# Feed-forward products of a decoder step in seven half-width products instead of eight

## The chip, the cores and the metric

The kernel runs on one core of a Trainium2 chip. The metric is device time in microseconds (us). Before the change the median of three runs is 1128.19 us (1126.08 to 1129.17). TensorE does the matrix products, VectorE (DVE in the profile), ScalarE (ACT) and GpSimd (POOL) the elementwise work, and SyncE (SP) issues most of the transfers. All data are float32, and TensorE handles a float32 product in two passes: where the program has one product, the profile counts two MATMUL and two LDWEIGHTS (weight load) records. "Pass" below means one such record.

## The reference

One step of a two-layer decoder over 256 prompt tokens and 8 x 4 sample tokens, 288 token columns in all. Layer 0 mixes tokens with an S5 state-space layer, layer 1 with sparse attention; both have attention into a memory beside it and an output projection. Each layer ends in a SwiGLU feed-forward block between two RMS norms, and only that block changes:

```python
D_MODEL = 1024
D_FF = 2816          # 22 tiles of 128
def swiglu_ffn(x, w_in, w_out):
    g, u = jnp.split(x @ w_in, 2, axis=-1)
    return (jax.nn.silu(g) * u) @ w_out
...
xp = xp + rmsnorm(swiglu_ffn(rmsnorm(xp, norm_ffn_pre[i]), w_ffn_in[i], w_ffn_out[i]), norm_ffn_post[i])
```

## The kernel before

Activations stand transposed: 128 features on the partitions and 288 token columns (`T`) in the free dimension. `X` is the residual, `Hn` the normed input (8 tiles), `HD` the hidden activations (22 tiles), `Z` scratch. Weights stream through three SBUF slots of 1 MB (`SLOTS`, tile name "slabs"); a slot is loaded again by SP when TensorE has released it.

The input half of the feed-forward block (`channel_mixer` on each engine, matmuls on L742) has 22 slabs. A slab holds the gate tile and the up tile of one hidden tile, each 8 products deep: 16 products, 32 passes of 288 columns. The first two slabs are interleaved over k, so that TensorE can start when the first tile of the norm is ready. Then a product with a matrix of ones (L483) sums the squares for the norm, whose root (ACT, L1231) and reciprocal (DVE, L1651) give `RST`. For each slab DVE scales the gate tile from its PSUM bank (L1690), ACT applies SiLU (L1307), GpSimd multiplies by `RST` (L1552), and DVE multiplies by the up tile from PSUM into `HD` (L1695).

The output half (L782) has 8 output tiles of 22 products each, from 16 slabs of 704 KB. ACT squares and scales every output tile (L1300, L1301), DVE adds the squares (L1643), and after the last tile come the sum by L483, root, reciprocal and the residual update (L1663, L1666). ACT makes the normed input from the updated residual (L1240).

Each engine runs its own instructions in the order in which the program wrote them; semaphores order them across engines. In layer 0, sixteen left-over passes of another product (L714) stand between the output projection and the feed-forward block, and after it comes the memory projection of layer 1 (L535), which needs nothing from it.

## Time and profile before

| | before |
|---|---|
| median of three runs | 1128.19 us |
| span of the profiled execution, first to last instruction | 1124.5 us |
| outside that span, by the median | 3.7 us |
| PE busy | 1070.4 us (95%) |
| DVE, ACT, POOL busy | 355.9, 201.5, 219.9 us |
| passes of the input half (L742) | 1408, 343.7 us busy |
| passes of the output half (L782) | 704, 171.2 us busy |

The profile is of one execution; no separate device time stands beside its span, so differences are worked out in the span and carried to the median. PE is the matrix product, PEld the weight load that runs beside it. Busy shares are averages over stages with different limits. The chain of waits goes back from the last instruction to what released it, and its pieces in order of time show which engine sets the pace in which stretch.

### The profile page before, as it was taken

The numbers are of one execution on the slowest core, as the hardware profiler recorded it, in microseconds if no ns is written. First come the engines' busy times: TensorE is split into PE (matmuls) and PEld (weight loads), VectorE is DVE, ScalarE is ACT, GpSimd is POOL, SyncE is SP. The second block draws the span as 40 slices with busy tenths as digits, with TensorE's granted clock in tenths as the row PEclk, the third lists the DMA queues.
The fourth block names the chain that finished last, engine by engine and source line by source line (L and its number), as shares of the span: only waits on it lengthen the run. The fifth ranks groups of instructions, "written<-read, shape, count | busy, mean of one in ns | idle before, by whom it ended". The sixth has DMA issues, their size and how long they took to land.

```text
span 1124.5 us, 16389 instructions
## 1 busy us (share of the span) xinstructions
PE 1070.4 (95%) x6364; PEld 785.5 (70%) x6364; DVE 355.9 (32%) x851; ACT 201.5 (18%) x497; POOL 219.9 (20%) x261
## 2 busy tenths in 40 slices
PE   7899999999999999999999999897698999999996
PEld 5666666666777777777776767555676777777774
DVE  4728777632141111110004224777004211110002
ACT  3321000002231000010013122476013100001000
POOL 0606766651001110100000004253000101010000
PEclk9999999999999999999999999999799999999998
DMA  8917443330434565575443326487541433433431
GB/s 329 367 41 265 131 137 113 113 113 1 158 112 163 212 242 213 216 317 211 133 165 117 112 76 191 142 275 312 235 170 48 177 128 135 149 118 114 138 129 68
DMA packets 48410, 185.15 MB, mean 165 GB/s; under 512 B 6866, under 2 KB 28627, under 8 KB 36947
## 3 DMA queue, kind: packets, MB, share of 16 engines
q1 hardware_dynamic: 43538, 158.99, 40.4%
q0 software_dynamic: 4224, 18.88, 4.7%
q10 hardware_dynamic: 576, 6.29, 1.5%
q8 instruction: 50, 0.82, 0.3%
q14 instruction: 22, 0.17, 0.1%
HBM read 180.36 MB, written 10.02 MB: 169 GB/s over the span
## 4 chain that ended last, share of the span: by engine, by line
PE 91%; DVE 4%; DMA 2%; issue 2%; ACT 1%; POOL 0%; DVEq 0%; SPq 0%; POOLq 0%
PE banks L742 31%; PE banks L508 15%; PE banks L782 15%; PE banks L714 15%; PE banks L535 2%; PE banks L1131 2%; PE banks L683 1%; DMA arena<-in_slcv,value_rows 1%; PE banks L1083 1%; PE banks L581 1%; PE banks L1051 1%; PE banks L696 1%; PE banks L1040 1%; PE banks L876 1%; PE banks L483 1%
## 5 line engine op out<-in xcount | busy, mean ns | idle before, releaser
L742 PE MATMUL banks<-normed,slabs 128*128 128x288 f32 x1408 | 343.7, 407 | 4.6 <-ACT normed L1240 4.6
L742 PEld LDWEIGHTS banks<-normed,slabs 128*128 128x128 f32 x1408 | 268.4, 191 | 79.5 <-issue 5.0
L782 PE MATMUL banks<-hidden,slabs 128*128 128x288 f32 x704 | 171.2, 406 | 1.4 <-issue 1.4
L714 PE MATMUL banks<-arena,phase 128*128 128x384 f32 x512 | 170.6, 490 | 0.0
L782 PEld LDWEIGHTS banks<-hidden,slabs 128*128 128x128 f32 x704 | 133.6, 190 | 39.0 <-issue 2.3
L714 PEld LDWEIGHTS banks<-arena,phase 128*128 128x128 f32 x512 | 95.6, 190 | 63.3 <-issue 0.2
L1552 POOL TENSOR_TENSOR projected<-projected,rstd 128x288 f32<-128x288 f32 x44 | 34.9, 794 | 439.7 <-ACT projected L1307 439.7
L508 PE MATMUL banks<-normed,slabs 128*128 128x288 f32 (+1 forms) x416 | 107.7, 411 | 1.2 <-ACT normed L1240 1.2
L508 PEld LDWEIGHTS banks<-normed,slabs 128*128 128x128 f32 (+1 forms) x416 | 75.5, 187 | 26.2 <-ACT normed L1240 3.2
L1643 DVE TENSOR_TENSOR normed<-normed 128x288 f32<-128x288 f32 x24 | 11.0, 458 | 197.2 <-ACT normed L1300 197.2
L1307 ACT ACTIVATE projected<-projected 128x288 f32<-128x288 f32 x44 | 19.5, 442 | 281.1 <-DVE projected L1690 281.1
L1695 DVE TENSOR_TENSOR hidden<-projected,banks 128x288 f32<-128x288 f32 x44 | 20.0, 454 | 138.8 <-PE banks L742 130.1
L508 PE MATMUL banks<-mixed,slabs 128*128 128x288 f32 x256 | 62.5, 406 | 1.5 <-DVE mixed L2129 1.5
L1690 DVE TENSOR_TENSOR projected<-banks,rstd 128x288 f32<-128x288 f32 x44 | 20.1, 457 | 127.8 <-PE banks L742 127.7
L508 PEld LDWEIGHTS banks<-mixed,slabs 128*128 128x128 f32 x256 | 48.6, 190 | 14.9 <-issue 1.6
L1300 ACT ACTIVATE normed<-banks 128x288 f32<-128x288 f32 x32 | 13.2, 411 | 243.9 <-PE banks L782 164.2
L407 POOL DMA_DIRECT2D arena<-in_slck x64 | 33.9, 530 | 96.1 <-PE banks L614 56.5
L535 PE MATMUL banks<-slabs,mixed 128*128 128x256 f32 x128 | 30.8, 404 | 7.7 <-DMA slabs<-in_w 7.7
L1593 POOL TENSOR_TENSOR phase_small<-normed,phase 128x512 f32<-128x512 f32 (+1 forms) x15 | 17.1, 1141 | 90.5 <-DVE normed L1843 61.4
L1651 DVE RECIPROCAL rstd<-rstd 128x288 f32<-128x288 f32 x8 | 15.6, 1953 | 59.9 <-ACT rstd L1231 59.9
L535 PEld LDWEIGHTS banks<-slabs,mixed 128*128 128x128 f32 x128 | 26.1, 205 | 11.8 <-DMA slabs<-in_w 7.7
L1842 DVE TENSOR_TENSOR_SCAN normed<-projected,normed 128x512 f32<-128x512 f32 (+1 forms) x15 | 25.6, 1704 | 0.5
(305 smaller groups left out, 1035.8 us busy)
## 6 DMA issues: line engine op xcount, KB each, us to landing
slabs<-in_wfi SPq DMA_DIRECT2D x44, 1024.0 KB, 4.9
slabs<-in_w SPq DMA_DIRECT2D x24, 1024.0 KB, 4.9
arena<-in_cmp SPq DMA_DIRECT2D x128, 192.0 KB, 2.8
slabs<-in_wfo SPq DMA_DIRECT2D x32, 704.0 KB, 4.1
arena<-in_slck POOLq DMA_DIRECT2D x64, 96.0 KB, 3.3
arena<-in_slck SPq DMA_DIRECT2D x64, 96.0 KB, 3.5
out_win_old<-in_winold SPq DMA_DIRECT2D x8, 762.0 KB, 6.3
arena<-in_wink SPq DMA_DIRECT2D x4, 768.0 KB, 5.7
```

Of the source, the lines that this page charges most:

```text
L407: eng.dma_start(AR[lo:lo + 64, a:a + 384], page(slck_in, r)).then_inc(kpage_loaded[c % 2][parity], 16)
L508: ins = nc.tensor.matmul(BK[b][0:n_out, 0:T], wt[:, k, c * P:c * P + n_out], rhs[:, k, :], start=(k == 0), stop=(k == kc - 1))
L535: ins = nc.tensor.matmul(BK[b][:, 0:256], MEMT[:, k, t * P:t * P + P], wt[:, k, :], start=(k == 0), stop=(k == KC - 1))
L714: ins = nc.tensor.matmul(out.rearrange("p h (g s) -> p h g s", s=8), W1S[:, c, a, j, :], PG[b % 2][:, :, c * 8 + j, :, :].rearrange("p g h ...
L742: return nc.tensor.matmul(BK[2 * (u % SLOTS) + c][:, 0:T], wt[:, k, c * P:c * P + P], Hn[:, k, :], start=(k == 0), stop=(k == KC - 1), ski ...
L782: ins = nc.tensor.matmul(BK[b][:, 0:T], wt[:, k, :], HD[:, 11 * kh + k, :], start=(kh + k == 0), stop=(kh * 11 + k == 21))
L1131: ins = nc.tensor.matmul(BK[6 + f][32 * q:32 * q + 32, c:c + n], probs[:, 48 * b + a:48 * b + a + 32], values(b)[:, c:c + n], start=first ...
L1307: A(z, z, ACT.Silu).then_inc(silu_done, 1)
L1552: tt(z, z, RST[:, :], ALU.mult).then_inc(up_done, 1)
L1690: banks.give(tt(z, BK[2 * (u % SLOTS)][:, 0:T], RST[:, :], ALU.mult), key)
L1695: banks.give(tt(HD[:, u, :], z, BK[2 * (u % SLOTS) + 1][:, 0:T], ALU.mult), up)
L1842: ch.tick(V.tensor_tensor_scan(w[:, 0:nn], d0, w[:, 0:nn], 0.0, ALU.mult, ALU.add))
```

## The change

Each two by two group of weight tiles, times two operand tiles, used to be four products of 288 columns. It becomes seven products of 144 columns (`TH2`): the two operand tiles are cut into left and right halves of the tokens, and Winograd's form of Strassen's scheme is used. The table names a weight side, an operand side, and the PSUM bank and slot in which it is summed:

```diff
+RAW = {"A22": 0, "A11": 1, "A21": 2, "A12": 3}
+SUMS = {"S1": 0, "R3": 1, "R2": 2, "S4": 3}
+PRODUCTS = {1: ("A11", "B11", "A", 0), 2: ("A12", "B21", "A", 1), 6: ("R2", "N2", "A", 2), 5: ("S1", "T1", "B", 0),
+            7: ("R3", "N3", "B", 1), 3: ("S4", "B22", "C", 0), 4: ("A22", "N4", "C", 1)}
+ORDER = (1, 2, 4, 6, 5, 7, 3)
-FI, FO = FC, 2 * KC
+FI, FO = FC, FC // 2
```

The input half keeps 22 slabs, each now 4 groups deep: 28 half-width products. The output half is 4 output pairs of 11 groups from 11 slabs of 1 MB: 28 half-width products for each slab too. In `ORDER` three products need no weight sum; the fourth in turn (number 6) waits for the slab's four sums.

DVE makes three weight sums for each slab (`weight_sums`: one instruction of 2 x 512 columns, one of 512), GpSimd the fourth (`last_weight_sum`, 512), into one of two buffers. GpSimd makes the operand sums, four instructions of 144 columns for each pair of tiles, and now also the whole product with the hidden gate. ACT copies the first product out of PSUM, and DVE puts the quadrants together from three banks:

```diff
+            def operand_sums(tiles, sums, j, done, each):
+                b11, b12 = tiles[:, 2 * j, 0:TH2], tiles[:, 2 * j, TH2:T]
+                b21, b22 = tiles[:, 2 * j + 1, 0:TH2], tiles[:, 2 * j + 1, TH2:T]
...
+                for at_, (out, x, y, op) in enumerate(((t1, b12, b11, ALU.subtract), (n2, b22, t1, ALU.add),
+                                                       (b12, b22, b12, ALU.add), (n4, b21, n2, ALU.subtract))):
...
             def channel_mixer(l):
+                for at_ in range(2):
+                    last_weight_sum(l, at_)
+                for j in range(4):
+                    pool.wait_ge(h_done, 8 * (2 * l + 1) + 2 * j + 2)
+                    operand_sums(Hn, BSUM, j, bsum_done, [l])
                 for u in range(FI):
+                    if u:
+                        last_weight_sum(l, u + 1)
+                    pool.wait_ge(gate_done, FI * l + u + 1)
+                    gate, up = GB[u % 5][:, 0:T], GB[u % 5][:, T:2 * T]
+                    ch.step(tt(up, up, RST[:, :], ALU.mult))
                     pool.wait_ge(silu_done, FI * l + u + 1)
-                    z = Z[:, 8 + u % SLOTS, :]
-                    tt(z, z, RST[:, :], ALU.mult).then_inc(up_done, 1)
...
+                    tt(HD[:, u, :], gate, up, ALU.mult).then_inc(hd_done, 1)
+                    if u % 2:
+                        pool.wait_ge(hd_done, FI * l + u + 1)
+                        operand_sums(HD, HSUM, u // 2, hsum_done, None)
+                for s in range(1, FO):
+                    last_weight_sum(l, FI + s)
...
+            def combine(name, l, g, dst):
...
+                dve.wait_ge(p1_copied, count)
+                banks.give(tt(outer, twice(q[1]), pair(bank["A"][:, TH2:3 * TH2]), ALU.add), key["A"])
+                banks.wait_given(dve, key["A"])
+                banks.take(dve, key["B"])
+                ch.step(tt(pair(dst[:, TH2:3 * TH2]), twice(q[3]), pair(bank["B"][:, 0:T]), ALU.add))
+                banks.give(tt(q[3], q[2], bank["B"][:, 0:TH2], ALU.add), key["B"])
+                banks.wait_given(dve, key["B"])
+                banks.take(dve, key["C"])
+                return tt(dst[:, TH2:3 * TH2], dst[:, TH2:3 * TH2], bank["C"][:, 0:T], ALU.add)
...
             def channel_mixer(l):
...
+                norm = 4 * l + 2
+                sum_squares(norm, Z[:, 9, :], [Z[:, 9 + k, :] for k in range(1, KC)])
+                fi_combined(l, 0)
+                weight_sums(l, 2)
+                inverse_root(norm)
+                gate_scaled(l, 0)
+                fi_combined(l, 1)
+                gate_scaled(l, 1)
+                for u in range(2, FI):
+                    weight_sums(l, u + 1)
+                    fi_combined(l, u)
+                    gate_scaled(l, u)
```

The output tiles are no longer squared by ACT from PSUM as they come, but from the combined tile, after DVE's last instruction for a pair. Some loads of layer 1 (`wink`, `SLCD`, half of the memory values) move behind the feed-forward block of layer 0, since their place holds the hidden sums or weight sums meanwhile.

On GpSimd, at the start of layer 0's feed-forward block, there was one wait and 22 equal instructions (`projected` is `Z`, `phase` holds the weight sums, `arena` the hidden sums). Before:

```order
L1604 COPY params<-phase_small 128x64
L1552 TENSOR_TENSOR projected<-projected,rstd 128x288 [waits silu_done] x22
L1534 MEMSET hidden 128x1024 [waits bank1_full]
```

and after, from the last two operand sums of the normed input on:

```order
L1628 TENSOR_TENSOR normed<-normed 128x144 [waits operand_sums_done]
L1628 TENSOR_TENSOR projected<-normed,projected 128x144 [waits operand_sums_done]
L1655 TENSOR_TENSOR projected<-projected,rstd 128x288 [waits gate_scaled,operand_sums_done]
L1659 TENSOR_TENSOR hidden<-projected 128x288 [waits mem_kv_stored,silu_done,pool_steps]
L1642 TENSOR_TENSOR phase<-slabs,phase 128x512 [waits third_weight_sum_done]
L1655 TENSOR_TENSOR projected<-projected,rstd 128x288 [waits gate_scaled]
L1659 TENSOR_TENSOR hidden<-projected 128x288 [waits silu_done,pool_steps]
L1628 TENSOR_TENSOR arena<-hidden 128x144 [waits hidden_made]
```

The first L1642 here makes the fourth sum for the third slab, and it stands behind the first slab's L1655 and L1659.

On DVE, in the same place, each slab had two instructions. Before:

```order
L1651 RECIPROCAL rstd<-rstd 128x288 [waits bank7_free]
L1690 TENSOR_TENSOR projected<-banks,rstd 128x288 [waits bank0_full,rstd_done]
L1695 TENSOR_TENSOR hidden<-projected,banks 128x288 [waits silu_scaled,mem_kv_stored,bank1_full]
L1690 TENSOR_TENSOR projected<-banks,rstd 128x288 [waits bank2_full]
L1695 TENSOR_TENSOR hidden<-projected,banks 128x288 [waits silu_scaled,bank3_full]
```

Now, from the scaling of the first gate on, seven for each slab:

```order
L1836 TENSOR_TENSOR projected<-projected,rstd 128x288 [waits bank2_free,rstd_done]
L1803 TENSOR_TENSOR projected<-projected,banks 128x2x144 [waits first_product_copied]
L1806 TENSOR_TENSOR projected<-projected,banks 128x288 [waits bank4_full,bank3_free]
L1807 TENSOR_TENSOR projected<-projected,banks 128x144 [waits dve_steps]
L1810 TENSOR_TENSOR projected<-projected,banks 128x288 [waits bank5_full,bank4_free]
L1836 TENSOR_TENSOR projected<-projected,rstd 128x288 [waits bank5_free]
L1789 TENSOR_TENSOR phase<-slabs 128x1024 [waits slab1_loaded,bank5_full]
L1791 TENSOR_TENSOR phase<-slabs,phase 128x512 [waits dve_steps]
```

The weight sums (L1789, L1791) of a slab stand between the gate of the slab two before it and the combining of the slab before it. On TensorE the third slab has one wait inside it, ahead of product 6 (`phase` on the weight side):

```order
L768 MATMUL banks<-normed,slabs 128x144 [waits bank1_free,bank2_free,bank0_free,slab0_loaded]
L768 MATMUL banks<-normed,slabs 128x144 x7
L768 MATMUL banks<-projected,slabs 128x144 x4
L768 MATMUL banks<-projected,phase 128x144 [waits weight_sums_done]
L768 MATMUL banks<-projected,phase 128x144 x7
L768 MATMUL banks<-normed,phase 128x144 x8
```

The slab thus begins with 12 products that need banks and the slab, and goes on with 16 that need GpSimd's sum too.

## Rows read from the trace of the kernel before

**Rows 1.** The page: busy time by engine, and the chain by engine.

```profile
PE 1070.4 (95%) x6364; PEld 785.5 (70%) x6364; DVE 355.9 (32%) x851; ACT 201.5 (18%) x497; POOL 219.9 (20%) x261
...
PE 91%; DVE 4%; DMA 2%; issue 2%; ACT 1%; POOL 0%; DVEq 0%; SPq 0%; POOLq 0%
```

**Rows 2.** The chain in order of time: start us, us, engine, line, passes.

```profile
330.24 15.52 PE banks L742 x64
346.24 155.20 PE banks L742 x640
502.14 85.60 PE banks L782 x352
589.00 13.83 PE banks L535 x64
...
852.89 17.28 PE banks L742 x64
870.66 155.20 PE banks L742 x640
1026.56 85.60 PE banks L782 x352
```

**Rows 3.** Groups by line and shape on TensorE: busy us, mean ns.

```profile
L742 PE MATMUL banks<-normed,slabs 128*128 128x288 f32 x1408 | 343.7, 407 | 4.6 <-ACT normed L1240 4.6
...
L734 PE MATMUL banks<-params,phase_small 128*127 128x64 f32 x48 | 6.2, 265 | 0.0
...
L1015 PE MATMUL banks<-cst,projected 128*128 128x128 f32 x12 | 1.5, 275 | 0.7 <-DVE projected L1707 0.7
...
L742 PEld LDWEIGHTS banks<-normed,slabs 128*128 128x128 f32 x1408 | 268.4, 191 | 79.5 <-issue 5.0
```

**Rows 4.** The same by line and shape on DVE.

```profile
L1663 DVE TENSOR_TENSOR projected<-projected,rstd 128x288 f32<-128x288 f32 x32 | 14.1, 450 | 0.1
...
L1731 DVE TENSOR_TENSOR phase<-phase 128x1536 f32<-128x1536 f32 x1 | 1.8, 1757 | 0.0
```

**Rows 5.** The same on POOL.

```profile
L1552 POOL TENSOR_TENSOR projected<-projected,rstd 128x288 f32<-128x288 f32 x44 | 34.9, 794 | 439.7 <-ACT projected L1307 439.7
...
L1563 POOL TENSOR_TENSOR mixed<-phase,params 128x512 f32<-128x512 f32 x8 | 9.4, 1169 | 0.6
...
L1569 POOL TENSOR_TENSOR phase_small<-mixed 128x128 f32<-128x128 f32 x2 | 1.1, 554 | 0.2
```

**Rows 6.** The timeline in the S5 stage, DVE beside POOL: start us, us.

```profile
195.07 1.26 POOL L1598 TENSOR_TENSOR phase_small<-phase_small,mixed 128x512 f32<-128x512 f32 x1
195.14 1.29 DVE L1839 TENSOR_TENSOR normed<-normed,stats 128x8 f32<-128x8 f32 x2
196.29 1.27 POOL L1599 TENSOR_TENSOR phase_small<-phase_small,mixed 128x512 f32<-128x512 f32 x1
196.47 2.18 DVE L1842 TENSOR_TENSOR_SCAN normed<-projected,normed 128x512 f32<-128x512 f32 x1
197.64 1.03 POOL L1609 TENSOR_TENSOR s_small<-phase_small,stats 128x16 f32<-128x16 f32 x1
```

**Rows 7.** The timeline at the start of the feed-forward block, layer 0.

```profile
327.63 0.83 DVE L1663 TENSOR_TENSOR projected<-projected,rstd 128x288 f32<-128x288 f32 x2
...
329.64 0.52 ACT L1240 ACTIVATE normed<-residual,params 128x288 f32<-128x288 f32 x1
...
345.59 0.65 PE L483 MATMUL banks<-projected,cst 128*128 128x288 f32 x2
...
346.28 0.50 ACT L1231 ACTIVATE rstd<-banks,cst 128x288 f32<-128x288 f32 x1 [11.23 <-PE banks L483]
...
346.81 1.95 DVE L1651 RECIPROCAL rstd<-rstd 128x288 f32<-128x288 f32 x1 [9.87 <-ACT rstd L1231]
```

**Rows 8.** The timeline there in layer 1, and after its last output tile.

```profile
852.88 0.52 ACT L1240 ACTIVATE normed<-residual,params 128x288 f32<-128x288 f32 x1
...
1112.20 0.41 ACT L1300 ACTIVATE normed<-banks 128x288 f32<-128x288 f32 x1 [9.87 <-PE banks L782]
```

**Rows 9.** DMA issues: KB each, median us to landing.

```profile
slabs<-in_wfi SPq DMA_DIRECT2D x44, 1024.0 KB, 4.9
```

More of the change, by code:

```diff
@@ L461, in trunk_kernel, with slab @@
             n += FO
+        def slab(n):
+            return W[:, n % SLOTS if n < FIRST["out", 1] else (n + 2) % SLOTS, :]
         block = ctx.enter_context(nc.Block())
@@ L736, in compress_v, with bank_group, product @@
                 banks.filled(ins, ("cv", b))
+            def bank_group(name, l, g):
+                for at_, part in enumerate("ABC"):
+                    banks.fill(pe, (name, l, g, part), 3 * (g % 2) + at_)
+            def product(name, l, g, x, n, i, operands, sums, begun, last):
+                w, v, part, slot = PRODUCTS[x]
+                key = (name, l, g, part)
+                side = slab(n)[:, 512 * RAW[w] + P * i:512 * RAW[w] + P * i + P] if w in RAW else \
+                    WSUM[sums % 2][:, 512 * SUMS[w] + P * i:512 * SUMS[w] + P * i + P]
+                out = BK[banks.uses[key][0]][:, TH2 * slot:TH2 * slot + TH2]
+                ins = nc.tensor.matmul(out, side, operands[v], start=key not in begun, stop=last, skip_group_check=True)
+                begun.add(key)
+                return ins
@@ new lines, in summed @@
+                def summed(j, units):
+                    for x, at_ in ((5, 1), (6, 2), (7, 3), (4, 4)):
+                        pe.wait_ge(bsum_done, 16 * l + 4 * j + at_)
+                        for u in units:
+                            ins = product("fi", l, u, x, n0 + u, j, operand_views(Hn, BSUM, j), u, begun, j == 3)
+                            if j == 3 and x == 6:
+                                banks.filled(ins, ("fi", l, u, "A"))
+                            if j == 3 and x == 7:
+                                banks.filled(ins, ("fi", l, u, "B"))
+                            if j == 3 and x == 4:
+                                banks.filled(ins, ("fi", l, u, "C"))
@@ L1616, in _ @@
             channel_mixer(0)
-            banks.take(pool, ("fo", 0, KC - 1))
+            banks.take(pool, ("fo", 0, 3, "C"))
             query_blocks(1, 15)
@@ new lines, in gate_scaled, with before_mixer @@
+            def gate_scaled(l, u):
+                banks.wait_given(dve, ("fi", l, u, "C"))
+                gate = GB[u % 5][:, 0:T]
+                tt(gate, gate, RST[:, :], ALU.mult).then_inc(gate_done, 1)
+            def before_mixer(norm):
+                l = norm // 4
+                weight_sums(l, 0)
+                add_squares(norm, range(1, KC - 2))
+                weight_sums(l, 1)
+                add_squares(norm, [KC - 2], last=True)
+                inverse_root(norm)
+                post_norm(norm)
@@ new lines, in add_squares @@
+            def add_squares(norm, tiles, last=False):
+                for j in tiles:
+                    dve.wait_ge(sq_done, 8 * norm + j + 1)
+                    ins = tt(Hn[:, 0, :], Hn[:, 0, :], Hn[:, j, :], ALU.add)
+                    if last and j == tiles[-1]:
+                        ins.then_inc(acc_done, 1)
+                    else:
+                        ch.step(ins)
+            def channel_mixer(l):
+                norm = 4 * l + 2
+                sum_squares(norm, Z[:, 9, :], [Z[:, 9 + k, :] for k in range(1, KC)])
+                fi_combined(l, 0)
+                weight_sums(l, 2)
+                inverse_root(norm)
+                gate_scaled(l, 0)
[5 more added lines that the diff above has]
+                    gate_scaled(l, u)
+                norm = 4 * l + 3
+                for s in range(FO):
+                    if s < FO - 1:
+                        weight_sums(l, FI + s + 1)
+                    for p in [p for p in range(4) if (11 * p + 10) // 4 == s]:
+                        if p == 1:
+                            add_squares(norm, [1])
+                        elif p == 2:
+                            add_squares(norm, [2, 3])
+                        elif p == 3:
+                            add_squares(norm, [4, 5], last=True)
+                        ins = combine("fo", l, p, Z_[:, 576 * p:576 * p + 576])
+                        banks.give(ins, ("fo", l, p, "C"))
+                inverse_root(norm)
+                post_norm(norm)
@@ L2230, in _ @@
             sp.dma_start(U[:, 0:4096], w1p_in).then_inc(w1p_loaded, 16)
[L2231 to L2236 removed]
+            load_stage("fo", 0, FO)
             load_stage("mem", 1, N_MEM_SLAB)
```

230 lines of the change are left out of this document (144 added, 86 removed).

## The prediction

> **What bounds the kernel now.** I read the busy times first: TensorE is busy for 95% of the span, every other engine for 32% or less, and 91% of the chain lies on TensorE [rows 1]. The chain in order of time then shows the feed-forward stretches, which is where the change acts [rows 2]: in each layer 64 passes for the first two slabs, 640 for the other twenty, and 352 of the output half, with nothing between them but the norm's sum. They add up to 15.52 + 155.20 + 17.28 + 155.20 + 2 x 85.60 = 514.4 us, almost half the span. Within 155.20 us a pass takes 242.5 ns. So the kernel gains what TensorE gains here, less what the other engines can't keep up with. DMA is no bound: a slab lands in 4.9 us [rows 9] and will be wanted every 6.9.
>
> **What a half-width pass costs.** The mean of 407 ns in the groups by shape [rows 3] is a latency and overlaps the next pass; the pace is what counts. At 288 columns it is 242.5 ns, at 256 columns 13.83/64 = 216.1 ns [rows 2]. The line through both gives 123.7 ns at 144 columns, and half of 242.5 is 121.3. The danger is the weight load, which is as long as before and stands ahead of each pass: LDWEIGHTS takes 191 ns [rows 3], more than 122. But that too is a latency. Twelve passes of 128 columns with full weight tiles (L1015) are busy for 1.5 us; less the last one's 275 ns that is 1.2/11 = 111 ns for each. Those are transposes, whose loads may be cheaper; the 48 products of only 64 columns with 127 weight columns (L734) take 6.2/48 = 129 ns each, with the tails of every burst in it. So the load's own pace lies under 129. Bounds 121.3 and 129 ns; I take 122.5, near the line, since the 129 has tails in it.
>
> **TensorE's sum.** 22 slabs of 28 products are 1232 passes for each layer, 11 slabs of the output half 616: 3696 in all against 4224. A slab of 56 passes takes 6.86 us (7.76 before). The whole is 3696 x 122.5 ns = 452.8 us, 61.6 us less than the 514.4 if nothing waits. At 129 ns it would be 476.8, 24 us more.
>
> **Do the others keep up inside the loop?** DVE, durations by the line through 450 ns at 288 columns and 1757 at 1536 [rows 4]: weight sums 1.22 + 0.68, combining 3 x 0.45 + 0.30, gate 0.45, together 4.0 us for each slab. GpSimd [rows 5]: fourth sum 1.17, two products of 0.79, and every second slab four sums of 144 columns, which I put at 0.57 each by the nearest row (554 ns at 128): 3.9 us on average. Both are under 6.86. They also hold each other up, though. Two DVE instructions on eight columns, issued just behind a GpSimd one, took 1.29 us, until GpSimd had ended; then a scan of DVE waited for the next GpSimd instruction, and GpSimd's 16 columns took 1.03 us beside the scan [rows 6]. In that stretch it is DVE instructions with both inputs in SBUF that stop. Of mine those are the weight sums and the gate, some 2.2 us for each slab with the hand-over taken out; the combining reads PSUM. Even if all 2.2 delay GpSimd, it needs 3.9 + 2.2 = 6.1 plus hand-offs of some 0.4, under 6.86. Its fourth sum has the whole slab before and 12/28 of its own slab (24 passes, 2.9 us) to be ready. Cost in the loop: nothing, with TensorE's products as the cover, and some 0.4 us for each slab and loop as the margin.
>
> **The start of each block, where they don't.** In layer 0 TensorE is held to 330.24 by other work [rows 2], and the second normed tile is there at 329.64 + 0.52 = 330.16 [rows 7], so needing two tiles costs nothing. From there GpSimd has 16 operand sums to make while DVE still has 10 instructions of the residual update and 7 of the squares. Alternating with DVE (pace 0.38 us: two in 0.83, of which 0.45 is the last's own [rows 7]), each costs 0.57 + 0.38 = 0.95: done at 330.2 + 16 x 0.95 = 345.4. TensorE alone would have ended the first slab (with its 32 passes of the second, 88 passes) at 341.0, so it waits 4.4 us. Without alternation the sums would be ready in time and the wait about 0.3; those are the ends.
> Next the norm's sum, 0.65, to 346.1; 24 passes of the second slab to 349.0; meanwhile root 0.50, copy 0.3 and combining 1.7 free the banks at 348.9. So the third slab starts at 349.1, 2.9 us later than before (346.24). Now DVE's queue is long: weight sums for the third slab until 350.9, the reciprocal 1.95 us, the gate at 353.4. On GpSimd that slab's fourth sum stands behind the first slab's two products: 355.2, then 356.4. TensorE wants it after 24 passes, at 352.0: another 4.4 us (3 to 6, if DVE and GpSimd meet less or more). After that the queues catch up.
> Twenty slabs and 4.4 make 141.6, so the output half starts at 490.7 and not at 502.14: gain 11.4 us. In layer 1 the second tile is there at 852.88 + 0.52 = 853.4 [rows 8]; the same course, with 0.5 us for the slower first passes (17.28 against 15.52 us before), starts the third slab at 872.8 and the output half at 1014.4 instead of 1026.56: gain 12.2.
>
> The Trainium skill (SBUF — State Buffer, section "Who interferes with whom") says that a DVE instruction with two SBUF inputs and a GpSimd one that reads SBUF shut each other out for a whole instruction. By that rule the sum is the one above; without it both starts would be some 4 us shorter.
>
> **The output half and the ends.** 616 passes are 75.5 us against 85.6: gain 10.1 in each layer. After the last pass stand, instead of one square (0.41 [rows 8]), DVE's last combining (0.45), a second square (0.3 more, overlapped) and a third part of the sum: 1.0 us more, which in layer 0 delays the memory projection directly behind it and in layer 1 the end. The update's instruction now multiplies twice: 0.3 at the end. What layer 0's update takes beyond that is covered by the 13.83 us of that projection. The loads moved into layer 1 have tens of us before their use: nothing.
>
> **Sum.** 11.4 + 12.2 + 20.2 - 1.0 - 1.3 = 41.5 us. Span 1124.5 - 41.5 = 1083.0; the median of the runs lies 3.7 above the span, so 1128.2 - 41.5 = 1086.7, rounded to 1087. Own range 1081 to 1096: 122.5 ns is uncertain by 1.2 (4.5 us in 3696 passes), each start by 2.
>
> **Rivals.**
> - *The starts are cheap.* GpSimd gets its turns without alternation, or its short instructions are under 0.5 us. For it: no row shows 144 columns. Against: rows 6. Both first waits fall from 4.4 to about 0.3: 1087 - 8 = 1079.
> - *The weight load sets the pace.* If a load of 128 columns can't follow another in under 129 ns, that is the pace: 1087 + 24 = 1111. For it: L734's 129 and the 191 ns latency. Against: tails, and L1015's 111.
> - *GpSimd and DVE exclude each other wholly, so that they set the pace in the input half* (the slower side). A slab then takes 4.0 + 3.9 + 0.7 of hand-offs = 8.6 us instead of 6.86: 40 slabs x 1.74 = +70, 1157 us, slower than before. It decides as soon as a slab takes over 7.8 us. Against: GpSimd's instruction at 195.07 took the same 1.26 us as the next at 196.29, though the DVE instructions beside them differ [rows 6]. A milder form, a slab at 7.7 us because short GpSimd instructions take 1 us beside DVE, would end at 1087 + 34 = 1121.
>
> **Chances.** Forecast 0.62; cheap starts 0.12; load pace 0.11; milder form 0.06; full exclusion or another such stall 0.09. A change within 0.3% (3.4 us) is about what a measurement here can't tell from none; of the milder form a third comes that near: 0.02. Faster 0.90, same 0.02, slower 0.08. The range from 1076 to 1112 leaves out some 0.15.
>
> **What would show it.** Right: a pace of 122 to 124 ns for the half-width products and no idle time before them from the fourth slab on; two waits of about 4 us at each block's start, the first ended by GpSimd's operand sums, the second by its fourth weight sum; 75 to 76 us for each output half; GpSimd's 144-column instructions at about 0.95 us while the residual is updated. Wrong: a pace near 129, idle time before product 6 in every slab, or GpSimd busy all through the input half with the matmuls waiting for it.

## The result, and the profile after

The changed kernel takes 1083.89 us (median of 4 runs, 1082.10 to 1084.98) beside 1128.26 us for the kernel before (4 runs, 1126.08 to 1129.17). The ratio is 0.9612, 95% interval 0.9598 to 0.9626: faster by 3.9%. The forecast was 1087 us, 3 us above it and inside both ranges. The profiled execution took 1082.1 us with a span of 1080.4 us.

The page of the kernel after, busy time by engine, the chain by engine, and the slabs' transfers:

```profile
PE 1017.5 (94%) x7952; PEld 841.8 (78%) x7952; DVE 573.8 (53%) x1145; ACT 209.5 (19%) x533; POOL 456.2 (42%) x491
...
PE 86%; DVE 6%; DMA 2%; POOL 2%; issue 2%; ACT 1%; DVEq 0%; SPq 0%; POOLq 0%
...
slabs<-in_wfi SPq DMA_DIRECT2D x44, 1024.0 KB, 4.7
```

Against [rows 1] TensorE is busy 53 us less, DVE 218 us and GpSimd 236 us more, and the chain has left TensorE for 5% of the span. The transfers are no slower than in [rows 9]. Where the chain goes stands in its order of time (start us, us, what):

```profile
329.96 4.11 POOL projected L1628
...
348.86 1.96 DVE rstd L1763
353.11 1.23 POOL phase L1642
354.39 211.51 PE banks L768 x1712
...
790.35 32.97 PE banks L526 x128
...
830.01 13.64 PE banks L768 x88
...
853.95 212.58 PE banks L768 x1712
```

These answer to [rows 2]. From 354.39 on, TensorE runs 1712 passes without a gap, 30 slabs and a half through both halves of the block. In 211.51 us that is 123.5 ns a pass; without the slower ones right after the gap it is 122.5. Ahead of it, for 24 us, the chain lies mostly on DVE and GpSimd. That is the start of the block, and most of the rest of this text is about it.

The block's time, from its first product's start to its last one's (read from the start times of the matmul records), and what lies between and behind the two blocks:

| us | before | before, second profile (`e_before`) | after | after, second profile (`e_control`) |
|---|---|---|---|---|
| layer 0 block | 257.27 | 257.27 | 235.36 | 235.33 |
| between the blocks | 265.56 | 266.20 | 264.41 | 265.08 |
| layer 1 block | 258.86 | 260.26 | 236.22 | 235.17 |
| behind it | 12.73 | 12.74 | 14.16 | 14.18 |

The blocks give 21.9 and 22.6 us, the tail takes 1.4. Layer 1's block differs by 1.4 us between the two profiles of the same kernel before: it begins with the granted clock at 0.50, until 856.0 in one and 859.2 in the other. By the second pair it gives 25.1 us. The stretch between the blocks, whose work is the same but for the moved loads, was 264.4 to 267.3 us in the twelve profiles with the new block (265.8 on average), and 265.6 and 266.2 before: what it seems to give in the first pair (1.2 us) lies within that spread.

In the middle of the input half two slabs look like this (the view of busy time in a stretch; time, then busy us and instructions of PE, PEld, DVE, ACT, POOL, granted clock, DMA share, GB/s):

```profile
375.00:388.70 13.70, 13.70 (x114) 13.70 (x113) 8.83 (x15) 1.45 (x5) 10.06 (x11) 1.00 0.62 231
```

TensorE is never idle. GpSimd works 5.03 us for each slab and not 3.9. Its groups by line and shape (busy us, mean ns, idle before) tell why:

```profile
L1642 POOL TENSOR_TENSOR phase<-slabs,phase 128x512 f32<-128x512 f32 x66 | 85.2, 1290 | 209.5 <-DVE phase L1791 209.5
...
L1655 POOL TENSOR_TENSOR projected<-projected,rstd 128x288 f32<-128x288 f32 x44 | 72.6, 1650 | 79.0 <-DVE projected L1836 79.0
...
L1659 POOL TENSOR_TENSOR hidden<-projected 128x288 f32<-128x288 f32 x44 | 48.4, 1100 | 3.5
...
L1628 POOL TENSOR_TENSOR arena<-hidden,arena 128x144 f32<-128x144 f32 x44 | 21.5, 490 | 3.4
```

The products of 288 columns took 794 ns in [rows 5]; beside DVE's weight sums they take 1650 and 1100. The 144 columns, for which there was no row, take 490 ns when nothing stands in their way.

### The profile page after: what moved, and what is told of

It reads as the page before. It is cut to its first block, busy times and chain, and to the rows that moved or that the text cites. A ratio compares the mean times of both kernels' runs of the same rounds, so it can differ in the third digit from the quotient of the medians.

```text
span 1080.4 us, 20363 instructions
## 1 busy us (share of the span) xinstructions
PE 1017.5 (94%) x7952; PEld 841.8 (78%) x7952; DVE 573.8 (53%) x1145; ACT 209.5 (19%) x533; POOL 456.2 (42%) x491
## 4 chain that ended last, share of the span: by engine, by line
PE 86%; DVE 6%; DMA 2%; POOL 2%; issue 2%; ACT 1%; DVEq 0%; SPq 0%; POOLq 0%
PE banks L768 41%; PE banks L526 16%; PE banks L732 15%; PE banks L553 3%; DMA slabs<-in_slcv,value_rows 2%; PE banks L701 1%; DVE rstd L1763 1%; POOL projected L1628 1%; PE banks L1144 1%; PE banks L599 1%; PE banks L714 1%; PE banks L1112 1%; PE banks L1101 1%; PE banks L937 1%; PE banks L501 1%
## 5 line engine op out<-in xcount | busy, mean ns | idle before, releaser
L1642 POOL TENSOR_TENSOR phase<-slabs,phase 128x512 f32<-128x512 f32 x66 | 85.2, 1290 | 209.5 <-DVE phase L1791 209.5
L1789 DVE TENSOR_TENSOR phase<-slabs 128x1024 f32<-128x1024 f32 x66 | 81.6, 1237 | 114.8 <-PE banks L768 64.8
L768 PE MATMUL banks<-projected,phase 128*128 128x144 f32 x704 | 99.3, 293 | 8.7 <-POOL phase L1642 7.9
L1655 POOL TENSOR_TENSOR projected<-projected,rstd 128x288 f32<-128x288 f32 x44 | 72.6, 1650 | 79.0 <-DVE projected L1836 79.0
L768 PE MATMUL banks<-normed,slabs 128*128 128x144 f32 x704 | 97.7, 290 | 5.8 <-ACT normed L1301 5.4
L768 PEld LDWEIGHTS banks<-projected,phase 128*128 128x128 f32 x704 | 93.4, 196 | 9.9 <-POOL phase L1642 8.3
L768 PE MATMUL banks<-normed,phase 128*128 128x144 f32 x704 | 99.4, 289 | 0.1
L768 PEld LDWEIGHTS banks<-normed,slabs 128*128 128x128 f32 x704 | 91.9, 193 | 7.0 <-issue 7.0
L526 PEld LDWEIGHTS banks<-normed,slabs 128*128 128x128 f32 (+1 forms) x416 | 75.5, 187 | 26.2 <-ACT normed L1301 3.2
L768 PEld LDWEIGHTS banks<-normed,phase 128*128 128x128 f32 x704 | 92.6, 193 | 0.4 <-POOL normed L1628 0.3
L1791 DVE TENSOR_TENSOR phase<-slabs,phase 128x512 f32<-128x512 f32 x66 | 65.2, 987 | 2.3
L768 PE MATMUL banks<-projected,slabs 128*128 128x144 f32 x352 | 52.2, 287 | 0.1
```

The costliest lines, as they stand in the source:

```text
L526: ins = nc.tensor.matmul(BK[b][0:n_out, 0:T], wt[:, k, c * P:c * P + n_out], rhs[:, k, :], start=(k == 0), stop=(k == kc - 1))
L768: ins = nc.tensor.matmul(out, side, operands[v], start=key not in begun, stop=last, skip_group_check=True)
L1642: tt(out[:, 1536:2048], slab(n)[:, 1536:2048], out[:, 1024:1536], ALU.subtract).then_inc(wsum_done, 1)
L1655: ch.step(tt(up, up, RST[:, :], ALU.mult))
L1789: ch.step(tt(out[:, 0:1024].rearrange("p (s n) -> p s n", s=2), raw[:, 1024:1536].unsqueeze(1).to_broadcast([P, 2, 512]), raw[:, 0:1024].r ...
L1791: tt(out[:, 1024:1536], raw[:, 512:1024], out[:, 0:512], ALU.subtract).then_inc(r2_done, 1)
```

## The start of the block, read from the timeline

The kernel after, GpSimd, DVE and TensorE from 329.9 us on (start us, us, then the idle time before and who ended it):

```profile
329.96 4.10 POOL L1628 TENSOR_TENSOR projected<-normed 128x144 f32<-128x144 f32 x1 [5.81 <-ACT normed L1301]
334.13 0.59 POOL L1628 TENSOR_TENSOR projected<-normed,projected 128x144 f32<-128x144 f32 x1
...
342.65 0.49 POOL L1628 TENSOR_TENSOR projected<-normed,projected 128x144 f32<-128x144 f32 x1
...
331.79 0.45 DVE L1779 TENSOR_TENSOR residual<-residual,projected 128x288 f32<-128x288 f32 x1
332.15 0.45 DVE L1774 TENSOR_TENSOR projected<-projected,rstd 128x288 f32<-128x288 f32 x1
332.52 0.81 DVE L1779 TENSOR_TENSOR residual<-residual,projected 128x288 f32<-128x288 f32 x2
333.26 4.43 DVE L1755 TENSOR_TENSOR projected<-projected 128x288 f32<-128x288 f32 x7
...
334.11 1.42 PE L768 MATMUL banks<-projected,phase 128*128 128x144 f32 x8 [0.69 <-POOL projected L1628]
```

GpSimd's first sum of 144 columns took 4.10 us. DVE meanwhile keeps its step of 0.37 us from one update instruction to the next (331.79, 332.15, 332.52) and loses nothing. The two engines did not take turns: DVE's unbroken stream kept GpSimd out until the update was over (333.3). Beside the seven additions of squares that follow on DVE (L1755) they do: a sum takes 0.59 us, and both engines go on by one instruction every 0.66 us (in the kernel before these additions follow each other every 0.49). After them a sum takes 0.49, and the sixteenth ends at 343.1.

Then the third slab, first its waits on TensorE's side, then what GpSimd and DVE do meanwhile:

```profile
348.86 1.95 DVE L1763 RECIPROCAL rstd<-rstd 128x288 f32<-128x288 f32 x1
350.84 0.46 DVE L1836 TENSOR_TENSOR projected<-projected,rstd 128x288 f32<-128x288 f32 x1
351.45 0.79 POOL L1655 TENSOR_TENSOR projected<-projected,rstd 128x288 f32<-128x288 f32 x1 [8.31 <-DVE projected L1836]
352.32 0.79 POOL L1659 TENSOR_TENSOR hidden<-projected 128x288 f32<-128x288 f32 x1
353.07 1.26 POOL L1642 TENSOR_TENSOR phase<-slabs,phase 128x512 f32<-128x512 f32 x1
...
359.86 1.26 POOL L1642 TENSOR_TENSOR phase<-slabs,phase 128x512 f32<-128x512 f32 x1
...
354.39 3.74 PE L768 MATMUL banks<-projected,phase 128*128 128x144 f32 x16 [3.98 <-POOL phase L1642]
```

GpSimd stands idle for 8.31 us, released by DVE's gate, which waited for the reciprocal; only then come its two products and the fourth sum. TensorE waits 3.98 us. (The L1642 at 359.86 makes the fourth slab's sum, which TensorE wants at 362.86: it is in time only because the third slab was late.) What follows is not in the forecast. The 16 passes from 354.39 on take until 357.96, 3.57 us instead of 1.96. The granted clock (the third column from the right here, columns as above) shows why:

```profile
350.40:354.30 3.90, 0.01 (x1) 0.00 (x0) 3.04 (x7) 0.62 (x2) 2.78 (x3) 0.97 0.23 95
...
355.00:357.40 2.40, 2.40 (x11) 2.40 (x11) 2.31 (x3) 0.41 (x2) 2.32 (x2) 0.50 0.01 3
357.40:360.00 2.60, 2.60 (x22) 2.60 (x22) 0.84 (x3) 0.00 (x0) 2.29 (x6) 0.98 0.00 0
```

0.50 is the lower of the clock's two levels, 1.2 GHz of 2.4, and it was granted behind 4 us without a product, on an engine that had been busy before. This wait costs 1.6 us beyond itself. In layer 1, behind the same wait, 0.50 lasts from before the first pass (853.95) until 859.3, and costs some 2.7 us; the 1712 passes there take 212.58 us instead of 211.51.

## The experiments

"Wait" is TensorE's, in layer 0 if not said otherwise. Times are medians; a time without interval is that of a single execution.

**1. The kernel after again** (`e_control`).

> The changed kernel itself again, as the measure for the others. Theory: about 1084 us, a ratio of 0.961 to the kernel before. It also tells whether the stretch between the value gather and the output projection of layer 1, which came out 4.6 us shorter in the changed kernel though nothing of it was edited, is chance: if it is chance, it takes between 39 and 44 us here as well, not always 39; if the edit shortened it (another order of slots and loads), it takes 39 again.

1082.05 us (1078.99 to 1083.25), ratio 0.9582 [0.9549, 0.9614]. The intervals of the two measurements touch. The blocks agree within 1.1 us (table above). The stretch ahead of layer 1's output projection is taken up with `e_before`.

**2. The fourth sum ahead of the first slab's products** (`e_sum_first`).

```diff
+                last_weight_sum(l, 2)
                 for u in range(FI):
-                    if u:
+                    if u > 1:
                         last_weight_sum(l, u + 1)
```

> GpSimd makes the fourth weight sum of the third slab ahead of the first slab's two products instead of behind them; nothing else is edited. Theory: the second wait (4.0 us ahead of product 6 of the third slab) is only this order in GpSimd's queue, and the eleven passes at 240 ns behind it are its after-effect. Both go, in both layers: 2 x (4.0 + 1.4) = 11 us less than the control, 1073. Rival: the wait is set by DVE (the reciprocal and the gate stand in its queue), so it stays, and the time is that of the control within 2 us.

1087.12 us (1085.81 to 1089.37), ratio 0.9635 [0.9605, 0.9666]: not a gain but 5 us more than `e_control` beside it (the blocks, 237.6 and 236.2 us, are 2.2 and 1.0 longer; the rest lies between them). The expectation fell. GpSimd and TensorE in this kernel:

```profile
354.64 1.71 POOL L1656 TENSOR_TENSOR projected<-projected,rstd 128x288 f32<-128x288 f32 x1 [1.28 <-DVE projected L1837]
...
359.50 1.35 POOL L1628 TENSOR_TENSOR arena<-hidden,arena 128x144 f32<-128x144 f32 x1
360.81 1.71 POOL L1642 TENSOR_TENSOR phase<-slabs,phase 128x512 f32<-128x512 f32 x1
...
362.57 1.81 PE L768 MATMUL banks<-projected,phase 128*128 128x144 f32 x6 [4.71 <-POOL phase L1642]
```

The third slab no longer waits. The fourth does, for 4.71 us: its sum stands, as before the edit, behind the second slab's product pair and the four sums of hidden columns, which nobody needs before the output half. What has changed is when TensorE wants it: at 357.9, where the third slab's wait had put that off to 362.9 (sum ready at 361.1). The one wait had hidden the other.

**3. Both moved** (`e_order`): the edit of 2, and the sums of hidden columns of two slabs go behind the next slab's fourth sum.

```diff
                     if u > 1:
                         last_weight_sum(l, u + 1)
+                        if u % 2 == 0:
+                            operand_sums(HD, HSUM, u // 2 - 1, hsum_done, None)
...
-                        operand_sums(HD, HSUM, u // 2, hsum_done, None)
+                operand_sums(HD, HSUM, FI // 2 - 1, hsum_done, None)
```

> GpSimd's order again: the fourth weight sum of the third slab ahead of the first slab's products, and from then on the sums of the hidden tiles behind the next slab's fourth weight sum instead of ahead of it. Theory as before: the third slab no longer waits; the fourth slab's sum is ready at the end of the second slab's products, some 1.6 us late instead of 5, too short for the slow passes to follow: 2 x (5.5 - 1.6) = 8 us under the control, 1074. Rival, DVE's queue is what is late: 1082 or more, with the wait in the fourth slab above 4 us.

1073.22 us (1073.06 to 1073.62), ratio 0.9512 [0.9496, 0.9528], 1% below the changed kernel. One wait is left:

```profile
357.24 1.27 POOL L1642 TENSOR_TENSOR phase<-slabs,phase 128x512 f32<-128x512 f32 x1
...
358.56 2.23 PE L768 MATMUL banks<-projected,phase 128*128 128x144 f32 x16 [1.10 <-POOL phase L1642]
```

After this short idle time 16 passes take 2.23 us, as anywhere. The granted clock there was 1.00. The blocks take 231.3 and 230.9 us, 4.1 and 5.3 less than after, though the wait shrinks by 2.9 only: the rest, 1.2 and 2.4 us, is the slow passes that no longer follow it.

**4. DVE makes all four weight sums** (`e_s4_dve`); GpSimd's calls of `last_weight_sum` are left out.

```diff
-                tt(out[:, 1024:1536], raw[:, 512:1024], out[:, 0:512], ALU.subtract).then_inc(r2_done, 1)
+                ch.step(tt(out[:, 1024:1536], raw[:, 512:1024], out[:, 0:512], ALU.subtract))
+                tt(out[:, 1536:2048], raw[:, 1536:2048], out[:, 1024:1536], ALU.subtract).then_inc(wsum_done, 1)
```

> DVE makes the fourth weight sum too, right behind its other three; GpSimd makes none. Since the run with GpSimd's order changed, the theory is that the wait in the third or fourth slab comes of GpSimd's whole queue at the start of a block (products, hidden sums and fourth sum behind one another, with instructions of 0.8 us that take 1.7 beside DVE's weight sums), not of one place in it. Then it goes with the fourth sum: no wait of 4 us in the third or the fourth slab and no passes at 240 ns behind it, 2 x (4.2 + 1.3) = 11 us under the control of 1082, 1071. DVE has the room: 4.0 + 0.7 us of 6.86 for each slab. Rival: DVE's own queue (reciprocal, gate, combining, weight sums) is what is late, and 0.6 us more for each slab makes it later: the wait moves to the fourth slab again and the time is 1082 or more.

1074.69 us (1073.09 to 1075.54), ratio 0.9527 [0.9511, 0.9543]; blocks 231.2 and 230.9. It meets 3 from the other side: with the sum out of GpSimd's queue the same 4 to 5 us of each block go. Two waits under 1 us stay, the longer one:

```profile
358.65 2.23 PE L768 MATMUL banks<-projected,phase 128*128 128x144 f32 x16 [0.76 <-DVE phase L1786]
```

**5. DVE pauses between the steps of the update** (`e_gap`): it waits for its own instruction after each tile's addition, so that there is a moment in which it has nothing in flight.

```diff
                         tt(X[:, k - 1, :], X[:, k - 1, :], Z[:, k - 1, :], ALU.add).then_inc(x_done, 1)
+                        if norm % 4 == 1:
+                            dve.wait_ge(x_done, KC * (norm // 2) + k)
```

> In the residual update ahead of each feed-forward block DVE waits for every second instruction to end before it issues the next. Theory: GpSimd's first operand sum took 4.1 us because DVE's stream of instructions with two SBUF inputs left no gap, and a waiting GpSimd gets in only at a gap; with gaps it takes under 1.4 us, the sums are made between DVE's instructions, and DVE's update takes some 4 us longer instead, so that the whole stays within 3 us of the control. Rival: the first instruction of its kind on GpSimd is slow by itself (or waits for something else), and takes 4.1 us again. Second rival, strict alternation, as the prediction had it: no difference in GpSimd's first instruction between this run and the control, both at 1 us, which the control's trace already speaks against.

1082.55 us. The same two engines at the same place:

```profile
330.63 0.57 POOL L1628 TENSOR_TENSOR projected<-normed 128x144 f32<-128x144 f32 x1 [6.05 <-ACT normed L1301]
331.27 0.59 POOL L1628 TENSOR_TENSOR projected<-normed,projected 128x144 f32<-128x144 f32 x1
...
331.43 0.74 DVE L1779 TENSOR_TENSOR residual<-residual,projected 128x288 f32<-128x288 f32 x1
332.21 0.63 DVE L1774 TENSOR_TENSOR projected<-projected,rstd 128x288 f32<-128x288 f32 x1
```

GpSimd's first sum takes 0.57 us and not 4.10, and DVE's instructions 0.63 to 0.74 and not 0.45. So the 4.10 was a wait for a gap in DVE's stream. The kernel after has its first gap where the additions of squares begin, as each of them waits for the one just before it, which the update's instructions don't: the first ends at 333.71, and GpSimd's sum at 334.06, 0.35 us behind it. Here DVE's instruction ends at 330.84 and GpSimd's at 331.20, the same 0.36 behind. With gaps the engines take turns, as forecast, but at 0.66 us a turn instead of 0.95. The update itself ends 3.5 us later (336.8). Layer 0's block takes 234.4 us (235.4 after), but starts 0.7 later, so that it ends at 565.3 instead of 565.6. The second wait stays at 3.98; TensorE goes on behind it 1.3 us earlier, at 353.1, and loses most of that again, as the granted clock is 0.50 until 358.3 and not 357.5.

**6. No lock** (`e_memset`): DVE fills the weight sums' place with a constant instead of adding, in instructions of the same sizes without SBUF input, which are also shorter (912 and 485 ns where the sums take 1237 and 987). The weight sums are left out.

> DVE fills the places of its three weight sums with a constant (no input is read), so the products are not those of the reference. Theory, that a DVE instruction with two SBUF inputs and a GpSimd instruction shut each other out: GpSimd's product with the up tile (L1655, 1.65 us) and with the gate (L1659, 1.10) go back to 0.79 each, and the whole takes as long as the control or some us less, since TensorE sets the pace. Rival, that those GpSimd instructions are slow for their own operands: they stay at 1.65 and 1.10.

1082.74 us, blocks 235.3 and 235.0: no change. But on GpSimd:

```profile
L1659 POOL TENSOR_TENSOR hidden<-projected 128x288 f32<-128x288 f32 x44 | 35.1, 797 | 3.4
L1655 POOL TENSOR_TENSOR projected<-projected,rstd 128x288 f32<-128x288 f32 x44 | 35.0, 796 | 124.1 <-DVE projected L1835 124.1
```

From 1650 and 1100 ns back to 796 and 797. So the exclusion by DVE's additions is what stretches them; it takes 51 us of GpSimd's time over the kernel, and costs nothing of the end.

**7. What is GpSimd's margin in the loop?** One, and two, more sums of 512 columns for each slab (`e_pool1`, `e_pool2`; they repeat the fourth).

```diff
+                for _ in range(2):
+                    ch.step(tt(out[:, 1536:2048], slab(n)[:, 1536:2048], out[:, 1024:1536], ALU.subtract))
                 tt(out[:, 1536:2048], slab(n)[:, 1536:2048], out[:, 1024:1536], ALU.subtract).then_inc(wsum_done, 1)
```

> One weight sum of 512 columns more on GpSimd for each slab (it repeats the fourth sum). Theory one (GpSimd hides in the loop while it is busy less than a slab's 6.86 us): 5.03 us in each slab of the input half become 5.03 + 1.27 = 6.3 us, the loop keeps its pace, but the waits at the starts take longer to be made up, so +0 to +5 us: 1082 to 1088. Theory two (GpSimd is on the path already): +1.27 us for each of 44 slabs, +56 us: 1138.

> Two weight sums of 512 columns more on GpSimd for each slab. Theory one (GpSimd's sum against 6.86 us decides): 5.03 + 2.54 = 7.57 us in each of 44 slabs of the input halves, 0.71 us over, +31 us and the longer starts: 1115 (1108 to 1128), GpSimd busy without gaps there; the output halves, with 3.8 us in each slab, keep their pace. Theory two (DVE and GpSimd hold each other up, so that what counts is the sum of both, 3 + 7.57 us and more): +2.5 us or more for each of 44 slabs, above 1190.

1089.25 and 1152.73 us. With one more, the loop still runs at full pace. The stretch from 400 to 460 us, `e_pool1`:

```profile
400.00:460.00 60.00, 60.00 (x492) 60.00 (x491) 45.22 (x62) 6.60 (x18) 55.53 (x55) 1.00 0.63 237
```

GpSimd is busy 93% of it and TensorE has no gap. The blocks take 239.1 and 237.4 us, longer by the starts (5.70 us between two passes' starts where it was 4.26, and slow passes behind them) and by one such gap in each output half, 2.0 us at 501.6 and 0.8 in layer 1. With two more, GpSimd's busy time is over a slab's time, and the price was +69 us where I had put 31 and the longer starts. The same stretch in `e_pool2`:

```profile
400.00:460.00 60.00, 52.67 (x396) 52.03 (x397) 40.62 (x50) 5.13 (x14) 54.42 (x50) 0.94 0.51 191
```

And one turn of its chain of waits:

```profile
415.19 2.14 POOL phase L1644
...
417.37 5.87 PE banks L768 x32
...
423.82 0.47 DVE projected L1838
...
424.36 1.72 POOL projected L1657
```

GpSimd is busy 91%, less than in `e_pool1`, though it is the bound. The chain is a ring: its sum lets TensorE finish a slab, that lets DVE combine and gate, and that lets GpSimd go on. Its next two turns take 17.15 and 16.44 us (the passes restart at 417.37, 434.52 and 450.96), 16.8 for two slabs instead of 13.7, while GpSimd's own part is 91% of it, 15.2. The longer turn has 5.87 us for 32 passes where the next one has 4.20: the granted clock fell to 0.50 there. Where it stays at 1.00, as in the following stretch, the passes restart every 16.44 us, 8.2 a slab:

```profile
482.00:515.00 33.00, 28.09 (x225) 27.55 (x224) 24.71 (x29) 2.93 (x8) 30.65 (x29) 1.00 0.69 270
```

GpSimd's work is 93% of that, 7.6 us a slab as well. So a loop whose margin is gone costs the ring's latency, not only the excess: 0.8 us too much work for each slab made it 1.4 us longer, and the fallen clock adds to it. Both theories' sums (1115, above 1190) missed, the first one in size, by half.

**8. What bounds a pass?** The half-width products compute 128 and 96 of their 144 columns (`e_narrow`, `e_narrow96`; the rest of the output is left out).

```diff
-                ins = nc.tensor.matmul(out, side, operands[v], start=key not in begun, stop=last, skip_group_check=True)
+                ins = nc.tensor.matmul(out, side, operands[v][:, 0:128], start=key not in begun, stop=last, skip_group_check=True)
```

> All half-width products take 128 of their 144 columns (the last 16 tokens of each half are left out); weight loads and everything else stay. Theory, that the columns streamed set the pace: a pass takes 109 ns instead of 122.5, 3696 x 13.3 ns = 49 us less than the control, 1035, if GpSimd keeps up at 6.1 us for a slab. Rival, that the load of 128 weight columns sets the pace: still 122 ns and 1084.

> The half-width products compute 96 of their 144 columns only (the rest of the output is left out). Theory one (a pass costs the larger of its stream, 122.5 ns at 144 columns and 81.7 ns at 96, and its weight load of 128 columns, about 112 ns as at 128 columns): spacing stays at 111 to 112 ns, span and time as with 128 columns, 1050 to 1053 us. Theory two (111.8 ns at 128 columns was the stream and a fixed part): the spacing falls to below 95 ns, and DVE and GpSimd set the loop instead.

1050.89 and 1047.96 us. The chain of `e_narrow` from 370 to 410 us, then that of `e_narrow96`:

```profile
369.99 40.09 PE banks L768 x359
```

```profile
369.95 40.09 PE banks L768 x359
```

359 passes in 40.09 us, 111.7 ns each, for both widths. A quarter fewer columns changed nothing: below 128 columns something else than the columns sets the pace, and 144 columns lie 11 ns above it. That it is the weight load, and not a fixed cost of each pass, shows in two small products of the kernel before, both 64 columns wide (`128*127` and `128*64` are rows and columns of the weights):

```profile
111.40 0.77 PE L734 MATMUL banks<-params,phase_small 128*127 128x64 f32 x6
...
813.41 0.88 PE L1184 MATMUL banks<-cst,normed 128*64 128x64 f32 x12 [0.53 <-issue]
```

By the start times of their records, a pass with 127 weight columns follows another in 111 ns (but the second of each six after 55), one with 64 weight columns in 58 (the second of the twelve after 77). Half the weight columns, half the time. So 111.7 ns is the pace of the loads of 128 columns. The Trainium skill (TensorE: Matmul & The Clock Gate, section "LDWEIGHTS (loading the stationary operand)") gives a load as its column count divided by 1.2, in ns, whatever the number of rows: 107 for 128 columns. The trace agrees within 5%, at 111.7.

**9. Everything together** (`e_best`): `e_order`, the pauses of `e_gap`, and on TensorE all products that need no operand sum ahead of the summed ones.

```diff
-                direct(0)
-                direct(1)
+                for j in range(4):
+                    direct(j)
                 summed(0, range(2))
-                direct(2)
-                direct(3)
```

> GpSimd's work in the order of need as in e_order, DVE's stream at the turn of the blocks broken as in e_gap, and the products that need no operand sum (all four pairs of rows) ahead of the summed ones. Theory one (the first wait is GpSimd held out by DVE's stream, the second its queue): both gains add, e_order's 1073.2 less some 2 us for each layer by e_gap, and the 1.4 us wait of e_order goes with the longer cover of direct products: 1068 us (1066 to 1071), and no wait over 1 us in the first four slabs. Theory two (the starts are bounded by something that all orders share, as DVE's own three sums): 1073, the waits of the same sum at another place.

1075.98 us (1075.27 to 1076.91), ratio 0.9543 [0.9527, 0.9559]: no gain over `e_order`, where the first theory had promised 5 us. Its blocks take 231.0 and 230.8 us, `e_order`'s 231.3 and 230.9; the 2.8 us more in the median lie outside them (between the blocks 267.3 against 265.1 us in the profiled runs, the range by chance given above). The chain of `e_best`:

```profile
334.16 0.63 DVE projected L1775
334.78 0.68 DVE residual L1780
...
336.83 6.64 PE banks L768 x52
```

GpSimd's operand sums have left it, but what stood beside them has taken its place: the residual update, whose instructions the turns with GpSimd have stretched to 0.63 and 0.68 us. The third slab starts at 347.0, as in `e_order` (347.1). The wait of 1.1 us in the fourth slab is there too.

**The kernel before once more** (`e_before`), for the stretch between the blocks.

> The kernel before, once more with a profile. From the start of the memory projection of layer 1 to the start of its output projection it took 226.8 us, the five profiles of changed kernels 222.1 to 224.3. If that is chance of the gathers, this one lies anywhere from 222 to 227; if the moved loads and slots make it shorter, it is 226.5 or more. The output projection behind it took 31.3 us before and 32.8 to 33.0 in all changed ones: if a slow stretch of TensorE's clock there comes of the edit, it is 31.3 again; if of chance, anything between.

1128.37 us, span 1126.3; its numbers are in the table above. Its output projection of layer 1 took 32.97 us like that of after, while in the execution of [rows 2] it took 31.28; `e_order` had 31.28 again. So this difference belongs to the execution, not to the change. From the first pass of the memory projection to that of the output projection it took 227.0 and 225.9 us before, and 222.3 to 226.1 in the twelve profiles of the new block: the two ranges overlap, but with two profiles of before it stays open whether the moved loads shorten that stretch a little.

## Why the prediction was right, and where it missed

- *Pace of a pass.* Forecast 122.5 ns, measured 122 to 123 (mean 122.5 of 3616 spacings under 160 ns). The interpolation from [rows 2] held; the 129 of L734 [rows 3] was made of tails: inside its bursts the start times, which the group's mean does not tell, already show 111 ns (experiment 8). The rival "the weight load sets the pace" falls at 144 columns by 11 ns, and would hold at 128.
- *The loop costs nothing.* Right, with less margin than its numbers said: GpSimd is busy 5.03 us for a slab and not 3.9, as the exclusion adds 50.9/44 = 1.2 (of the 2.2 allowed for). `e_memset` takes the exclusion away without a gain, `e_pool1` fills the margin without a loss, and `e_pool2` shows where the rival "GpSimd and DVE set the pace" begins: at 7.6 us of GpSimd's work for a slab, where a slab takes 8.2, or 8.4 with the falls of the clock.
- *The first wait.* The step "alternating with DVE, each costs 0.95" failed. The first sum took 4.10 us and the others 0.49 to 0.59; the sixteenth was ready at 343.1 and the first slab's products at 343.4, not 345.4. So the wait is 2.4 us, not 4.4. That is between the forecast and "cheap starts", by a course that neither described: no turns at all for 4 us, then turns of 0.66 us beside DVE's additions of squares and 0.57 alone.
- *The second wait.* Mechanism and size were right: 3.98 us against 4.4, ended by GpSimd's fourth sum behind the first slab's two products, at 354.3 instead of 356.4, since all came 2 us earlier. (The forecast's own terms free the banks at 346.1 + 0.5 + 0.3 + 1.7 = 348.6 and not at 348.9, which makes its wait 4.1.) Two things were missing. The wait does not belong to one place in the queue (`e_sum_first`), but to all of GpSimd's work that comes late because the reciprocal does (`e_order`, `e_s4_dve`). And it has an after-effect: sixteen passes mostly at half the clock, 1.6 us in layer 0 and some 2.7 in layer 1.
- *Sizes cancelled.* The third slab started 1.9 us earlier than forecast (347.2 for 349.1) and the second wait was 0.4 shorter; slow passes took 1.9 back (1.6 of them behind the wait): the output half starts at 490.3 (forecast 490.7). Layer 0's block gains 21.9 (forecast 11.4 + 10.1 = 21.5), layer 1's 22.6 (22.3), though the slow passes cost it 1 us more; by the second pair of profiles it gains 25.1. The forecast's fit to 0.4 us is in part luck.
- *The output half and the ends.* 75.3 us from first to last pass start (forecast 75.5). The tail is 1.4 us longer (1.3). The 1.0 us that should delay the memory projection came: from the block's last pass to its first one are 1.49 us in both profiles of before and 2.45 in `after` and `e_control`.
- *The sum.* Span 44.1 us less, forecast 41.5, so 2.6 more. The blocks gave 0.8 more; the stretch between them 2.2 (1.2 gained instead of 1.0 lost); the tail took 0.1 more, and the first block began 0.2 later. The 2.2 lie within what the stretch varies by in the two profiles of before and the twelve of the new block, and are luck as far as the forecast goes.
- *The base.* The forecast took the time outside the span as 3.7 us, by setting a median beside another execution's span. In the profiled run of after it is 1.7 us, in `e_before` 2.1. This did no harm, as the gain was taken from the median, but the 3.7 was no property of the kernel.

What stays open is why the granted clock fell behind some gaps of one length and not behind others, and whether the moved loads shorten the stretch between the blocks.

## What to carry to other kernels

When work moves to idle engines, sum their busy time for the loop, but look for the price at the loop's start, where they are late: there a helper's queue is best written in the order in which the bound engine needs it, and moving one instruction only moves the wait to the next slab unless all the work that nobody awaits moves behind it. A gap of 4 us on a busy TensorE cost 1.6 to 2.7 us beyond itself. And halving the width of a product pays only down to the pace of its weight load, here 111.7 ns for 128 weight columns, which lies just under the 122.5 of 144 columns.

## What the runs showed of the hardware that I had not expected

- An engine can be kept out for many instructions of the other: GpSimd's sum of 144 columns took 4.10 us beside DVE's unbroken stream of instructions with two SBUF inputs, 0.57 us when DVE waited for each tile, 0.49 us alone. The Trainium skill (SBUF — State Buffer, section "Who interferes with whom") has whichever of the two starts first hold the shared ports for its whole instruction. The exclusion agrees with the trace (1650 and 1100 ns fall to 796 and 797 without DVE's reads). But a wait for the end of one instruction would be 0.45 us; here the measurement decides, and says some ten.
- Behind 3.98 us without a product the granted clock was 0.50 for the first 3.1 us of passes in layer 0 and the first 5.3 in layer 1; behind 1.10 us it stayed at 1.00. In `e_pool2` it fell behind some of the gaps of 2.7 us between two starts (at 448.2) and not behind others (at 498.3), so the gap's length alone does not decide it.
- A pass of 64 columns took 111 ns with 127 weight columns and 58 with 64: how narrow a product pays depends on the width of its weights.
- With GpSimd's work at 7.6 us for a slab of 6.86, each slab took 8.2 where the clock held and 8.4 where it fell: nearly twice the excess, through the ring of waits.
